# One hybrid decoder step on one core: the order of the scan's chunks, with the sixteen meta positions as a chunk of their own

**Trace summary.** One profiled execution on the slowest core, in us unless ns is written; L12 is line 12 of the kernel. 1 busy time (PEld: TensorE's weight loads), 2 busy tenths in 40 slices (PEclk: granted clock), 3 DMA queues, 4 the chain that ended last, 5 costly groups with the idle time before them and its releaser, 6 DMA issues.

```text
span 2511.2 us, 47456 instructions
## 1 busy us (share of the span) xinstructions
PE 2401.8 (96%) x18932; PEld 2247.4 (89%) x18932; DVE 1689.3 (67%) x2553; ACT 992.6 (40%) x1674; POOL 465.8 (19%) x300
## 2 busy tenths in 40 slices
PE   8999999998689999999999999999997989999999
PEld 8999999874456899999999999999996769999999
DVE  5333345686673589579889488777657974795794
ACT  3221223221233355345455245332547532453452
POOL 3320343135000500000400000400564303100000
PEclk9999999997579999999999999999998979999999
DMA  4223223235204112222322322323352012123222
GB/s 163 94 88 124 94 78 112 73 128 165 97 35 169 67 68 97 95 94 89 113 85 93 105 89 89 128 112 117 127 205 97 2 51 101 68 102 101 101 89 98
DMA packets 61054, 251.25 MB, mean 100 GB/s; under 512 B 9376, under 2 KB 25888, under 8 KB 41056
## 3 DMA queue, kind: packets, MB, share of 16 engines
q1 hardware_dynamic: 56672, 223.94, 25.4%
q0 software_dynamic: 4224, 25.17, 2.9%
HBM read 233.58 MB, written 15.49 MB: 99 GB/s over the span
## 4 chain that ended last, share of the span: by engine, by line
PE 84%; DVE 6%; issue 4%; ACT 3%; POOL 2%; DMA 0%; DVEq 0%; ACTq 0%; POOLq 0%
PE acc L688 23%; PE acc L809 23%; PE acc L658 18%; PE acc L1407 4%; PE acc L795 1%; PE acc L1708 1%; PE acc L1565 1%; PE acc L1729 1%; POOL xT L3185 1%; PE acc L2661 1%; PE acc L1475 1%; PE acc L1717 1%; ACT wh L401 1%; PE acc L2708 1%; POOL wl L3176 1%
## 5 line engine op out<-in xcount | busy, mean ns | idle before, releaser
L401 ACT ACTIVATE wh<-raw 128x2048 fp32r<-128x2048 f32 x134 | 256.3, 1913 | 420.6 <-PE acc L688 320.0
L658 PE MATMUL acc<-xa,wh 128*128 128x268 f32 x2208 | 364.4, 287 | 12.0 <-DVE xa L469 12.0
L460 DVE TENSOR_TENSOR wl<-raw,wh 128x2048 fp32r<-128x2048 f32 x124 | 294.2, 2372 | 100.0 <-ACT wh L401 99.9
L809 PE MATMUL acc<-xe,wh 128*128 128x268 f32 (+1 forms) x1680 | 326.1, 285 | 0.4 <-DVE scr L1204 0.4
L809 PE MATMUL acc<-xa,wh 128*128 128x268 f32 (+1 forms) x1680 | 325.8, 285 | 0.6 <-ACT sq L1048 0.4
L658 PEld LDWEIGHTS acc<-xa,wh 128*128 128x128 f32 x2208 | 309.0, 189 | 12.2 <-issue 12.0
L688 PE MATMUL acc<-gh,wh 128*128 128x268 f32 (+1 forms) x1408 | 288.1, 286 | 8.2 <-DVE wl L460 6.8
L688 PE MATMUL acc<-gh,wl 128*128 128x268 f32 (+1 forms) x1408 | 287.0, 285 | 0.0
L688 PE MATMUL acc<-gl,wh 128*128 128x268 f32 (+1 forms) x1408 | 286.6, 285 | 0.0
L809 PEld LDWEIGHTS acc<-xa,wh 128*128 128x128 f32 x1680 | 260.9, 188 | 1.7 <-DVE scr L1204 1.0
L809 PEld LDWEIGHTS acc<-xe,wh 128*128 128x128 f32 x1680 | 260.6, 188 | 1.2 <-DVE scr L1204 0.8
(11 more groups left out here) (491 smaller groups left out, 4606.9 us busy)
## 6 DMA issues: line engine op xcount, KB each, us to landing
raw<-in_w_ffn_in SPq DMA_DIRECT2D x88, 1024.0 KB, 4.8
raw<-in_w_ffn_out SPq DMA_DIRECT2D x32, 768.0 KB, 4.3
raw<-in_w_ssd_in SPq DMA_DIRECT2D x21, 1024.0 KB, 4.8
raw<-in_w_ffn_out SPq DMA_DIRECT2D x32, 640.0 KB, 3.9
raw<-in_w_attn_in SPq DMA_DIRECT2D x9, 1024.0 KB, 5.1
kic<-in_kpages SPq DMA_DIRECT2D x64, 128.0 KB
xT<-in_state_ssm SPq DMA_DIRECT2D x8, 1024.0 KB, 8.2
out_hs<-xT SPq DMA_DIRECT2D x8, 1024.0 KB, 6.4
```

The source lines that it names most:

```text
L401: nc.scalar.activation(wh[:, slot], raw[:, slot], ACT.Copy).then_inc(wh_ready, 1)
L460: nc.vector.tensor_tensor(wl[:, slot], raw[:, slot], wh[:, slot].bitcast(F32), ALU.subtract).then_inc(wl_ready, 1)
L658: mm = nc.tensor.matmul(acc[:, slot * 4 + 2 * t + h, 0:(N - lo) // 2], w[:, slot, c:c + P], x[:, kt, half_of(lo, h)], start=(kt == 0 and w ...
L809: mm = nc.tensor.matmul(bank(n, number), w[:, slot, c:c + P], x_pair(f, low, i)[:, m0:m0 + hc], start=(number in (1, 2, 5) and i == 0 and ...
```

**Old kernel.**

| | us |
|---|---|
| median of 3 runs | 2510.61 (2509.22 to 2512.33) |
| the profiled execution: its own time | 2512.94 |
| its span | 2511.2 |
| TensorE busy (page, part 1) | 2401.8 (96%) |
| VectorE busy | 1689.3 (67%) |
| ScalarE busy | 992.6 (40%) |
| GpSimd busy | 465.8 (19%) |

**Reference program.**

```python
def ssd_chunked(x, dt, a, bm, cm, h0, chunk):
    ...
    decay = jnp.exp(jnp.where(causal, seg, -jnp.inf))
    cb = jnp.einsum('bclgn,bcsgn->bclsg', cr, br)
    y_diag = jnp.einsum('bclsg,bclsgh,bcsghp->bclghp', cb, decay, xr)
    decay_s = jnp.exp(a_cum[:, :, -1:] - a_cum)
    states = jnp.einsum('bcsgn,bcsgh,bcsghp->bcghpn', br, decay_s, xr)
    chunk_decay = jnp.exp(a_cum[:, :, -1])
    def step(h, inp):
        st, dec = inp
        return dec[..., None, None] * h + st, h
    h_final, h_prev = lax.scan(step, h0.reshape(B, G, Hg, P, N), ...)
    y_off = jnp.einsum('bclgn,bcghpn,bclgh->bclghp', cr, h_prev, jnp.exp(a_cum))
    y = (y_diag + y_off).reshape(B, L, SSD_HEADS, P)
    return y, h_final.reshape(B, SSD_HEADS, P, N)
...
ys, hs, cs = ssd_mixer(xs, norm_mix[i], *sp, state_conv[j], state_ssm[j], ((0, DEC_SEQ, DEC_SEQ),))
...
y_prompt = xp[:, N_META:]
```

**Modification.** The chunks are now 16 meta positions, then four of 128, and the first four units (the meta chunk's) make only the state: no decay matrix, no product of B and C, no y. Their front turns x and B, their back makes the state. All counts of waits that belong to y are shifted by four (`q = k - SG`). In the gate rounds the order of work is moved: on ScalarE the state's decay stands ahead of the weight's cut, and SiLU of a tile pair behind it; on GpSimd the state's step stands ahead of the low part of the weights; on VectorE the first eviction of a round stands between the two halves of the read-out; the DMA queue issues a state's load and store ahead of the weights. Two of the `ssd_out` weight chunks are cut inside the scan (before: one).

```diff
@@ -2494,9 +2494,11 @@
-    SCHUNKS = [(c, min(P, T - c * P)) for c in range(5)]
+    SCHUNKS = [(4, 0, META)] + [(c, META + c * P, P) for c in range(4)]
...
-    UNITS = [(c, g, m, slice(c * P, c * P + m), slice(g * GEXP, (g + 1) * GEXP)) for c, m in SCHUNKS for g in range(SG)]
+    UNITS = [(c, g, m, slice(first, first + m), slice(g * GEXP, (g + 1) * GEXP)) for c, first, m in SCHUNKS for g in range(SG)]
+    READ = len(UNITS) - SG
@@ -2543,12 +2545,12 @@
         for b in range(12):
-            if b < 10:
-                weights(13 + b)
             if 2 <= b - 3 < S:
...
                 store_state(sp, b - 4)
+            if b < 10:
+                weights(13 + b)
             if b == 4:
@@ -2649,12 +2650,13 @@
-            for j in range(2):
-                pe.wait_ge(w_ready, 2 * k + j + 1)
-                if k:
-                    pe.wait_ge(e_ready, 2 * k + j - 1)
-                elif j == 0:
-                    pe.wait_ge(epilogue_done, BASE["ssd_out"] + CREDIT)
+            q = k - SG
+            if k == 0:
+                pe.wait_ge(epilogue_done, BASE["ssd_out"] + CREDIT)
+            for j in range(2 if q >= 0 else 0):
+                pe.wait_ge(w_ready, 2 * q + j + 1)
+                if q:
+                    pe.wait_ge(e_ready, 2 * q + j - 1)
@@ -2669,38 +2671,40 @@
-            if k:
-                pe.wait_ge(cb_ready, k)
+            if q < 0:
+                return
+            if q:
+                pe.wait_ge(cb_ready, q)
...
-            if c:
-                pe.wait_ge(h_ready, k - SG + 1)
-                if k > SG:
-                    pe.wait_ge(yo_ready, k - SG)
-                nc.tensor.matmul(acc[0:m, OFFBANK, :], xbc[:, BC + g, cols], hst[:, heads].rearrange("p h d -> p (h d)"),
-                                 start=True, stop=True).then_inc(yoff_done, 1)
+            pe.wait_ge(h_ready, q + 1)
+            if q:
+                pe.wait_ge(yo_ready, q)
+            nc.tensor.matmul(acc[0:m, OFFBANK, :], xbc[:, BC + g, cols], hst[:, heads].rearrange("p h d -> p (h d)"),
+                             start=True, stop=True).then_inc(yoff_done, 1)
...
-            if k:
-                pe.wait_ge(y_read, k)
-            else:
+            q = k - SG
+            if k == 0:
...
-            if c:
-                pe.wait_ge(yo_ready, k - SG + 1)
+            if q >= 0:
+                if q:
+                    pe.wait_ge(y_read, q)
+                pe.wait_ge(yo_ready, q + 1)
...
-            pe.wait_ge(xr_ready, k + 1)
-            for i in range(GEXP):
-                if i % 4 == 0:
-                    pe.wait_ge(m_ready, 2 * k + i // 4 + 1)
-                mm = nc.tensor.matmul(acc[i % 2 * HD:(i % 2 + 1) * HD, YBANK, i // 2 * P:i // 2 * P + m], xr[0:m, k % 2, i],
-                                      Et[0:m, k % 2, i, 0:m], start=(c == 0), stop=True, skip_group_check=True)
-            mm.then_inc(y_done, 1)
+                pe.wait_ge(xr_ready, k + 1)
+                for i in range(GEXP):
+                    if i % 4 == 0:
+                        pe.wait_ge(m_ready, 2 * q + i // 4 + 1)
+                    mm = nc.tensor.matmul(acc[i % 2 * HD:(i % 2 + 1) * HD, YBANK, i // 2 * P:i // 2 * P + m], xr[0:m, k % 2, i],
+                                          Et[0:m, k % 2, i, 0:m], start=False, stop=True, skip_group_check=True)
+                mm.then_inc(y_done, 1)
@@ -2834,9 +2838,7 @@
-        gate_silu(0)
...
-            act_round(act, base + 14 + b, 0, 0)
@@ -2846,40 +2848,46 @@
-            gate_silu(b)
-        decayed_state(S - 1)
-        def unit_steps(k):
-            c, g, m, cols, heads = UNITS[k]
-            if k >= 2:
-                act.wait_ge(seg_done, 2 * (k - 1))
+            if b < 7:
+                act_round(act, base + 14 + b, 0, 0)
+            gate_silu(b - 1)
+        def unit_steps(q):
+            c, g, m, cols, heads = UNITS[q + SG]
+            if q >= 2:
+                act.wait_ge(seg_done, 2 * (q - 1))
...
-                ins = nc.scalar.activation(Wt[0:m, k % 2, i, 0:m], strict[0:m, 0:m], ACT.Copy,
+                ins = nc.scalar.activation(Wt[0:m, q % 2, i, 0:m], strict[0:m, 0:m], ACT.Copy,
...
+        decayed_state(S - 1)
+        act.wait_ge(chunk_done, base + 21 + CREDIT)
...
+        gate_silu(7)
+        unit_steps(1)
...
-        unit_steps(1)
...
-            for j in range(2):
-                act.wait_ge(seg_done, 2 * k + j + 1)
-                if k >= 2:
-                    act.wait_ge(y_done, k - 1)
+            q = k - SG
+            for j in range(2 if q >= 0 else 0):
+                act.wait_ge(seg_done, 2 * q + j + 1)
+                if q >= 2:
+                    act.wait_ge(y_done, q - 1)
...
-            if k + 2 < len(UNITS):
-                unit_steps(k + 2)
-            if k == 2:
-                act_round(act, base + 22, 0, 0)
+            if q >= 0 and k + 2 < len(UNITS):
+                unit_steps(q + 2)
+            if k in (0, 2):
+                act_round(act, base + 21 + k // 2, 0, 0)
@@ -3009,10 +3017,12 @@
 
-        def read_out(s):
+        def read_out(s, between=None):
 
...
                 j = 2 * s + hf
+                if hf and between:
+                    between()
                 dve.wait_ge(hs_ready, j + 1)
@@ -3042,8 +3052,7 @@
                 nc.vector.tensor_scalar(strict, upto1[:], -1.0, 1.0, ALU.mult, ALU.add).then_inc(strict_ready, 1)
-            gate_out(b, 0)
-            read_out(b - 1)
+            read_out(b - 1, lambda: gate_out(b, 0))
             gate_out(b, 1)
@@ -3052,7 +3061,19 @@
+        def scaled_inputs(k):
+            c, g, m, cols, heads = UNITS[k]
+            dve.wait_ge(xturned, k + 1)
+            if k - 2 >= SG:
+                dve.wait_ge(y_done, k - 2 - SG + 1)
+            if k >= 2:
+                dve.wait_ge(xd_ready, k - 1)
+            nc.vector.tensor_tensor(xr[0:m, k % 2], acc[0:m, XBANK, :].rearrange("p (h d) -> p h d", d=HD),
+                                    dtok[0:m, c, heads].unsqueeze(2).broadcast_to([m, GEXP, HD]), ALU.mult).then_inc(xr_ready, 1)
...
+        scaled_inputs(0)
@@ -3088,22 +3107,24 @@
-            dve.wait_ge(y_done, k + 1)
-            for t in range(GAIN):
-                n = g * GAIN + t
-                xx = xbc[:, n, cols]
-                ins = nc.vector.scalar_tensor_tensor(xx, xx, featp[:, 0, n:n + 1], acc[:, YBANK, t * P:t * P + m], ALU.mult, ALU.add)
-                ins.then_inc(y_read if t == GAIN - 1 else dve_side, 1)
+            q = k - SG
+            if q >= 0:
+                dve.wait_ge(y_done, q + 1)
+                for t in range(GAIN):
+                    n = g * GAIN + t
+                    xx = xbc[:, n, cols]
+                    ins = nc.vector.scalar_tensor_tensor(xx, xx, featp[:, 0, n:n + 1], acc[:, YBANK, t * P:t * P + m], ALU.mult, ALU.add)
+                    ins.then_inc(y_read if t == GAIN - 1 else dve_side, 1)
...
-            if c == 0:
+            if q < 0:
...
-                dve.wait_ge(hd_ready, k - SG + 1)
+                dve.wait_ge(hd_ready, q + 1)
...
-            dve.wait_ge(y_read, SG * 4 + g + 1)
+            dve.wait_ge(y_read, SG * 3 + g + 1)
@@ -3218,8 +3239,9 @@
         for b in range(1, 8):
-            rest(base + 14 + b)
             stepped_state(b - 1)
+            if b < 7:
+                rest(base + 14 + b)
             if b == 1:
@@ -3232,12 +3254,14 @@
                                     ALU.mult).then_inc(xd_ready, 1)
-            if c:
+            if k >= SG:
                 pool.wait_ge(yoff_done, k - SG + 1)
...
                                         ALU.mult).then_inc(hd_ready, 1)
-            if k == 3:
+            if k == 5:
+                rest(base + 21)
+            if k == 9:
                 rest(base + 22)
```

More of the change, by code:

```diff
@@ L2599, in turn_dt @@
             pe.wait_ge(epilogue_done, BASE["ssd_in"] + 13 + CREDIT)
-            for c, m in SCHUNKS:
-                m = m + S if c == 4 else m
-                mm = nc.tensor.transpose(acc[0:m, 5, c * SH:(c + 1) * SH], sq[0:SH, c * P:c * P + m], ident[0:SH, 0:SH])
+            for c, first, m in SCHUNKS:
+                mm = nc.tensor.transpose(acc[0:m, 5, c * SH:(c + 1) * SH], sq[0:SH, first:first + m], ident[0:SH, 0:SH])
             mm.then_inc(dt_turned, 1)
@@ L2715, in pe_ssd @@
             unit_back(k)
-        pe.wait_ge(y_read, SG * 5)
+        pe.wait_ge(y_read, READ)
         pe.wait_ge(h_ready, SG * 5)
-        pe.wait_ge(e_ready, 2 * len(UNITS))
+        pe.wait_ge(e_ready, 2 * READ)
         pe.wait_ge(bt_ready, len(UNITS))
-        pe.wait_ge(cb_ready, len(UNITS))
-        pe.wait_ge(yo_ready, len(UNITS) - SG)
+        pe.wait_ge(cb_ready, READ)
+        pe.wait_ge(yo_ready, READ)
         pe.wait_ge(xr_ready, len(UNITS))
@@ L3025, in dve_ssd @@
         nc.vector.tensor_copy(dt_x0[:, 0:4 * SH], acc[:, 5, 0:4 * SH]).then_inc(dve_side, 1)
-        chain.link(nc.vector.tensor_copy(dt_x0[0:24, 4 * SH:5 * SH], acc[0:24, 5, 4 * SH:5 * SH]))
```

(20 more changed lines are left out.)

**Outcome.** Faster: a run takes 0.62% less time than it did.

| | before | changed |
|---|---|---|
| median, us | 2511.44 (4 runs, 2509.22 to 2512.33) | 2495.98 (4 runs, 2495.91 to 2497.41) |
| the profiled execution: its own time | 2512.94 | 2495.91 |
| its span | 2511.2 | 2494.2 |

The ratio is 0.9938, with a 95% interval of 0.9924 to 0.9952: 15.5 us faster, where 21 were forecast.

The account below looks back on a forecast made before the run. TensorE was taken to bound the scan, a full unit every 5.93 us. Last y at 2002 instead of 2025.2 is 23 us earlier, less 2 discounted: 21 us, 2489.6; predicted 2490 us, likely 2483 to 2499.

Parts of the forecast that it names:

- Gate rounds: 2.9 us back, because the state's step no longer stands behind the weight split.: Gate rounds: TensorE's 2.9 us behind VectorE's evictions come back; last spreading of B and C ends near 1890.0, not 1892.9.
- The last read-out of a state ends 8 us after the last spreading.: Handover: VectorE starts the last outer product at once, not 7.2 us late; last read-out ends some 8 us later, at 1898.
- Four state units at 2.5 us each, then the first y 2 us later.: Scan's start: four state-only meta units, estimated 2.5 us each, reach 1908; the first full unit's y ends near 1910.
- Sixteen full units at 5.93 us.: Scan, bound by TensorE: after the first full unit, fifteen more at 5.93 us are 89 us, to 1999.
- 3 us for two weight chunks inside the scan.: Scan: two weight chunks now cut and split inside it add 3 us, so the last y ends at 2002, before 2025.2.
- What follows is unchanged.: After the scan's last y: no change, so the 23 us gained by then carry through.
- The way to slower, rounds starved of weights or states.: Gate rounds: weight split waits for state's load, decay, update; seven rounds starve TensorE 4 us each, near 2518; slower 0.03.
- a discount of 2: Taken off the summed gain for dependent meta units at a low clock: 23 us becomes 21.

**Why the prediction was right in direction and held the time in its range, and which of its steps missed.**

The forecast was 21 us faster (2490 us, range 2483 to 2499); 15.5 were measured (2496.0). **The main cause of the gain is the new order of work in the gate rounds and at the handover to the scan. With that order alone, and the chunks as before, the kernel took 2496.7 us, against 2496.0 for the whole change. The new cut of the chunks brought nothing beyond it; and two weight chunks whose low parts GpSimd makes inside the scan cost 5 to 7 us: without them the changed kernel took 2490.7 us, and with them moved to where VectorE was idle 2489.3.** The new order is a set of moves on four queues (ScalarE, GpSimd, VectorE and DMA) that no run took apart.

- *Gate rounds: 2.9 us back, because the state's step no longer stands behind the weight split.* Right, and too small: from the start of the work for the samples to the end of the last spreading of B and C the rounds took 101.4 us instead of 106.6. Beside 2.9 us of waits, the kernel before had a lower clock behind them (granted 0.98 in 1839 to 1870 us and 0.95 in 1870 to 1893; in the changed kernel 1.00).
- *The last read-out of a state ends 8 us after the last spreading.* Right: 8.8 us, where the kernel before had 17.2. VectorE began the last outer product at once (1886.9, the end of the spreading), not 7.2 us later, and the first state product started 7.6 us after the spreading. TensorE's wait of 13.4 us for ScalarE's first Wt went too: in the kernel before Wt began 12.0 us behind the last spreading, behind a late SiLU and a state's decay, and with the new order in the old chunks 3.1 us ahead of its end. There the way to the first y fell from 23.5 to 11.9 us. Here is most of the gain.
- *Four state units at 2.5 us each, then the first y 2 us later.* **This is the step that failed.** The last state product ended 24.1 us after the last spreading (forecast: 18), the first y 29.2 us after it (forecast: 20, or 22 with the 2 us taken off the sum for a low clock). The first three state units began 3.8 and 3.2 us apart, at half clock; before the last of them stands a full unit's front (6.4 us, of which its decay products took 3.78 instead of 1.95), and another full front before the first y. How much of the excess is the clock and how much the chain from VectorE over GpSimd to TensorE stays open: with four extra products before the state units the clock fell all the same. In both orders of work the state units moved the first y back by 17.3 us (11.9 to 29.2, and 23.5 to 40.8), while the 16-row units taken away made the scan, with its low parts' cost equal, only 13.2 us shorter (106.9 to 93.7, and 100.4 to 87.2).
- *Sixteen full units at 5.93 us.* Right: without low parts in the scan it took 87.2 us from first to last y, which is 14 times 5.93 and a last 4.12.
- *3 us for two weight chunks inside the scan.* Half of what it cost. The two low parts lengthened the scan by 6.6 us (93.7 against 87.15 without them), 5.3 by the medians. A VectorE product with both inputs in SBUF that met one of them took 6.49 us with its fellow instead of 2.16, and VectorE's operations of a full unit already add up to 5.6 of its 5.93 us. The kernel before had paid for one such low part too, 6.8 us by the medians: without it, it took 2506.0. In the traces its scan was 8.3 us shorter than that of the kernel before: 4.3 among the full units, and 4.0 in the 16-row units at the end, which ran at a clock falling to 0.50 with the low part and, but for the last, at 1.00 without it. Whether the low part lowered the clock is not shown.
- *What follows is unchanged.* Nearly: from the last y to the end it took 484.4 us instead of 486.1. In the 20 us behind the last y the granted clock was 0.63 instead of 0.50; with the order alone, where the 16-row units still end the scan, it was 0.51 and the stretch 485.8 us.
- *The way to slower, rounds starved of weights or states.* Did not come: TensorE had no wait in 1808 to 1887 us, with DMA at 235 GB/s instead of 199 in the kernel before (1808 to 1893).

The sum came nearer than its terms. In the profiled execution the span is 17.0 us shorter. The forecast's terms were 2.9 us for the rounds, 3.5 for the handover (23.5 to 20) and 16.7 for the scan (108.7 to 92), 23.1 in all, less a discount of 2. Measured were 5.2 for the rounds, 5.7 lost in the handover, 15.0 for the scan, and 2.5 outside of them (0.8 before the rounds, 1.7 behind the scan). The handover alone missed by 9.2 us; that the time still fell inside the range is partly luck, since the discount, the rounds and the stretches outside made up 6.8 of it.

Why the new cut seemed to pay when made alone (2506.0 us, 5.8 below the kernel before): it was the low part, which then fell among the state units. The kernel before without a low part and without the cut took the same 2506.0 us (6.8 below the kernel before, measured beside it as 2512.8). In both orders of work the cut by itself measured nothing that the spread of the runs would show: 2506.0 with it against 2506.0 without, and 2496.0 against 2496.7. By the traces it costs 4.1 us from the last spreading to the last y and gives 1.4 to 2.7 back behind it. It is useful only in that it opens a stretch, that of the state units, in which GpSimd can make a low part for nothing.

On what GpSimd and VectorE share: the Trainium skill, "GPSIMD Engine Reference", section "8. Key points", says that GpSimd shares its SBUF interfaces with VectorE, with contention where a VectorE instruction has two SBUF inputs. The traces agree: the product of Et and the mask took 6.49 us for two beside a low part, not 2.16, while an eviction with one input in PSUM took 0.69 us beside another low part, and 0.70 without one beside it. Left open are the state units' length at the upper clock and why the stage's first row stands between 1783.8 and 1788.3 us in the traces. Each trace is one execution, and the kernel before alone spread from 2509.5 to 2515.2 us over 13, so this may be scatter; differences of a few us between two traces' spans are not evidence, and the comparisons above rest on the medians and on lengths inside the stage.

**What to carry to other kernels.**

When a cycle of waits runs through several engines, reorder each engine's own queue so that the work for the next round doesn't stand in front of the work that the others wait for: such moves together gave 15 us here, without a product fewer. Small dependent units moved from a stage's end to its start saved nothing here; price such units by their chain, the clock they run at and the fill behind them, not by their share of a full unit. An off-path GpSimd operation with large SBUF operands should stand where VectorE is idle or reads PSUM: beside a VectorE that was 95% full, two of these 5 us operations lengthened the scan by 6.6 us.

**What the runs showed of the hardware that was not expected.**

A VectorE product with two SBUF inputs that starts beside a GpSimd operation of 128x2048 isn't slowed by a share: it took 5.0 us and ended only after the other had (1921.73 against 1921.18 us), while GpSimd's took 4.97 us instead of 4.63. An eviction with one input in PSUM wasn't touched. In the changed kernel's timeline, first the eviction, then the low part beside it:

```profile
1852.26 0.69 DVE L3001 TENSOR_TENSOR zT<-acc,rstd 128x520 f32<-128x520 f32 x1
```

```profile
1852.10 4.63 POOL L3197 TENSOR_TENSOR wl<-raw,wh 128x2048 fp32r<-128x2048 f32 x1
```

The granted clock fell over the state units even where extra products filled the time ahead of them: the first state product took 1.12 us there, the third 2.07, and the mean granted clock of 1894.5 to 1911 us was 0.67 instead of 0.55 in the changed kernel. The longest gap in TensorE's work ahead of that third product was 1.4 us. A busy TensorE did not keep it up either: in 2014.8 to 2021.9 us of the kernel before TensorE shows no gap (7.1 us busy of 7.1), and the granted clock was 0.50; what it worked on there were products of the 16-row units. The same products, up to the last unit, ran at 1.00 in the kernel before without its low part. What decides between the two is not shown.
